# Transposes of x from its first piece, small transposes behind the eighth k-step, 32 taps ahead of the sample's softmax

**Profiler page.** How to read it: one execution, slowest core, us unless ns; L and a number is a source line. 1 busy time by engine, 2 the same in 40 slices (tenths; PEclk the granted TensorE clock), 3 DMA queues, 4 the chain that set the end, 5 groups by cost and what they waited for, 6 DMA issues and landing times.

```text
span 1784.6 us, 27443 instructions
## 1 busy us (share of the span) xinstructions
PE 1646.4 (92%) x10024; PEld 1511.8 (85%) x10024; DVE 1116.6 (63%) x1846; ACT 655.4 (37%) x1427; POOL 789.2 (44%) x438
## 2 busy tenths in 40 slices
PE   5689999999888999788998799999999999999998
PEld 5588899898325777578997799999999999999997
DVE  5835799997756788448666844554554553554466
ACT  5435666772215654322344333213213113113123
POOL 1241134235999886086420144434434434434441
PEclk9799999998888999789998899999999999999999
DMA  7121112232750000434330011111111111111112
GB/s 277 59 73 47 48 52 67 61 95 72 220 158 1 1 1 1 131 104 127 89 95 13 24 48 60 48 49 48 48 49 48 37 48 47 48 48 48 48 40 101
DMA packets 150753, 119.59 MB, mean 67 GB/s; under 512 B 11140, under 2 KB 132220, under 8 KB 150354
## 3 DMA queue, kind: packets, MB, share of 16 engines
q1 hardware_dynamic: 140469, 111.15, 20.5%
q10 hardware_dynamic: 10157, 6.67, 1.2%
HBM read 102.46 MB, written 16.00 MB: 66 GB/s over the span
## 4 chain that ended last, share of the span: by engine, by line
PE 58%; issue 5%; DVE 3%; POOL 2%; ACT 2%; DMA 0%; DVEq 0%; POOLq 0%; ACTq 0%
PE ps L2072 45%; PE ps L2064 3%; PE ps L2418 3%; PE ps L2400 3%; PE ps L2706 1%; POOL w_lo L791 1%; PE ps L2437 1%; POOL w_hi L789 1%; DVE c_h L1828 0%; DMA w_raw<-in_w_o 0%; PE ps L2554 0%; PE ps L2453 0%; PE ps L2520 0%; PE ps L2545 0%; PE ps L2498 0%
## 5 line engine op out<-in xcount | busy, mean ns | idle before, releaser
L2072 PE MATMUL ps<-h_hi,w_hi 128*128 128x344 f32 (+3 forms) x1784 | 581.6, 326 | 27.9 <-DVE xT L1796 9.9
L2072 PE MATMUL ps<-h_lo,w_hi 128*128 128x344 f32 (+3 forms) x1784 | 575.1, 322 | 0.0
L2072 PE MATMUL ps<-h_hi,w_lo 128*128 128x344 f32 (+3 forms) x1784 | 575.0, 322 | 0.0
L789 POOL TENSOR_SCALAR w_hi<-w_raw 128x1024 fp32r<-128x1024 f32 (+1 forms) x125 | 140.4, 1123 | 842.8 <-PE ps L2072 707.2
L2072 PEld LDWEIGHTS ps<-h_hi,w_hi 128*128 128x128 f32 (+1 forms) x1784 | 338.5, 190 | 36.8 <-DVE xT L1796 13.5
L791 POOL TENSOR_TENSOR w_lo<-w_raw,w_hi 128x1024 fp32r<-128x1024 f32 (+1 forms) x125 | 336.0, 2688 | 10.4
L2072 PEld LDWEIGHTS ps<-h_lo,w_hi 128*128 128x128 f32 (+1 forms) x1784 | 338.3, 190 | 2.7
L2072 PEld LDWEIGHTS ps<-h_hi,w_lo 128*128 128x128 f32 (+1 forms) x1784 | 338.3, 190 | 0.4
L1999 DVE TENSOR_TENSOR xT<-xT,ps 128x344 f32<-128x344 f32 x240 | 123.0, 513 | 151.2 <-PE ps L2072 150.3
L1980 DVE SCALAR_TENSOR_TENSOR up_conv<-up,fw,up_conv 128x1024 f32<-128x1024 f32 x44 | 61.2, 1392 | 207.4 <-ACT upl L1405 207.4
L2072 PE MATMUL ps<-g_hi,w_hi 128*128 128x344 f32 (+2 forms) x528 | 169.0, 320 | 3.2 <-DVE xT L1999 3.2
(11 more groups left out here) (377 smaller groups left out, 2695.4 us busy)
## 6 DMA issues: line engine op xcount, KB each, us to landing
w_raw<-in_w_up SPq DMA_DIRECT2D x44, 512.0 KB, 3.8
w_raw<-in_w_in SPq DMA_DIRECT2D x24, 512.0 KB, 3.8
w_raw<-in_w_o SPq DMA_DIRECT2D x24, 512.0 KB, 3.8
w_raw<-in_w_down SPq DMA_DIRECT2D x22, 512.0 KB, 3.7
s_k_page<-in_cache_k SPq DMA_DIRECT2D x32, 256.0 KB, 2.9
s_v_pages<-in_cache_v SPq DMA_DIRECT2D x32, 256.0 KB, 3.0
x_spill<-xT SPq DMA_DIRECT2D x1, 4128.0 KB, 13.7
x_tok<-in_x_prompt SPq DMA_DIRECT2D x4, 1024.0 KB, 6.8
```

The costliest lines, as they stand in the source:

```text
L789: pool.tensor_scalar(view(wh), view(wr), 1.0, 0.0, ALU.mult, ALU.add).then_inc(w_hi, 1)
L2072: mm = pe.matmul(out, view(w)[:, k, m0:m0 + m], x(k), start=(k == 0 and q == 0), stop=(k == ktiles - 1 and q == 2))
```

**Timings so far.**

| | before |
|---|---|
| median of 3 runs | 1793.38 us (1786.88 to 1798.42) |
| profiled execution: its time, its span | 1786.44 us, 1784.6 us |
| TensorE busy | 1646.4 us (92%) |
| VectorE busy | 1116.6 us (63%) |
| ScalarE busy | 655.4 us (37%) |
| GpSimd busy | 789.2 us (44%) |
| longest waits of TensorE in all | 12.1 us for the last parameter vector, 11.7 us for a toeplitz copy of ScalarE |

**Computes.**

```python
h = rmsnorm(x, lw['norm_mix'])
q, k, v, qi, ki, wi, glu = split(h @ lw['w_in'])
a = attn_fn(q, k, v, qi, ki, wi)               # top-k by an indexer, then softmax; prompt and sample
u = glu[..., :512] * sigmoid(glu[..., 512:])
u_ext = concatenate([conv_prev, u], axis=1)
c = silu(layernorm(causal_dwconv(u_ext, conv_dw, conv_db), ...))   # depthwise, 31 taps
x = x + concatenate([a, c], axis=-1) @ lw['w_o']
x = x + mem_attend(rmsnorm(x, ...), w_cq, mem_k, mem_v, w_co)      # 256 memory tokens
# then a convolved, gated FFN and a last rmsnorm
```

**Patch.** Four things move. (1) The identity's load counts to the first piece of x, and TensorE transposes each piece as it lands; the parameter vectors are transposed ahead of the thirteenth group of transposes. (2) The transposes of the convolution and FFN weights and of the FFN cache, and the toeplitz rows, all stand behind the eighth k-step; ScalarE's copies of them stand among its copies of the normalised halves. (3) The first two memory turns follow there; the other two take their place at unit 6. (4) 32 taps instead of 6 stand ahead of the sample's softmax, 28 instead of 30 behind it, and every item of the loop has one tap, where those of the last three blocks had two.

```diff
@@ -222,7 +222,7 @@
 LAST_RES = 6 + 48 + 24 * (NG - 1)
 Y_CHUNK = (0, 0, 0, 1, 1, 1, 2, 2, 2)
 POOL_FIRST = 36
-TAPS_SAMPLE, TAPS_IN = (6, 30), (1, 1, 1, 1, 1, 2, 2, 2)
+TAPS_SAMPLE, TAPS_IN = (32, 28), (1, 1, 1, 1, 1, 1, 1, 1)
 N_TAPS = 4 * CW
 assert sum(TAPS_SAMPLE) + NH * sum(TAPS_IN) == N_TAPS
 POOL_AFTER_NB = {2: 1, 3: 1, 4: 2, 5: 2, 6: 3, 7: 4}
@@ -653,7 +653,7 @@
             sp.dma_start(xs[:, 2 * p:2 * p + 2, :], A["x_prompt"][0, 2 * p * P:2 * (p + 1) * P, :].rearrange("(t p) d -> p t d", p=P)).then_inc(x_in[p], 16)
 
         x_tiles(0)
-        sp.dma_start(ident[:, :], A["c_ident"]).then_inc(par_in, 16)
+        sp.dma_start(ident[:, :], A["c_ident"]).then_inc(x_in[0], 16)
         x_tiles(1)
         for i, n in enumerate(("norm_mix", "norm_mem_q", "norm_mem_kv", "norm_ffn")):
             sp.dma_start(prm[8 * i:8 * i + 8, :], A[n][0].rearrange("(r c) -> r c", c=P)).then_inc(par_in, 16)
@@ -889,9 +889,10 @@
     def _(act):
         self_ = Chain(act, act_self)
 
-        act.wait_ge(par_t, 1)
-        act.activation(vec[:, :], ps[:, 7, 0:52], ACT.Copy).then_inc(par_c, 1)
         for n in range(0, 2 * NB, 2):
+            if n == 14:
+                act.wait_ge(par_t, 1)
+                act.activation(vec[:, :], ps[:, 7, 0:52], ACT.Copy).then_inc(par_c, 1)
             act.wait_ge(xt_t, n + 1)
             act.activation(xT[:, 0:4, n // 2 * P:(n // 2 + 1) * P],
                            ps[:, n % 4, :].rearrange("p (k n) -> p k n", k=4), ACT.Copy).then_inc(xt_c, 1)
@@ -906,16 +907,10 @@
             if k >= 2:
                 act.wait_ge(n_acc, k - 1)
             act.activation(nsq[k % 2][:, :], xT[:, k, :], ACT.Square).then_inc(n_sq, 1)
-        act.wait_ge(par_t, 2)
-        act.activation(cw[:, :], ps[:, 7, 64:64 + CW * CT], ACT.Copy)
-        act.activation(fw[:, :, :], ps[:, 6, 0:4 * 2 * FT].rearrange("p (j c) -> p j c", j=4), ACT.Copy).then_inc(par_c, 1)
         for c in range(3):
             cols = slice(c * CH, (c + 1) * CH)
             act.wait_ge(n_var, c + 1)
             act.activation(nr[:, cols], nr[:, cols], ACT.Sqrt).then_inc(n_rstd, 1)
-        act.wait_ge(par_t, 3)
-        act.activation(cf[:, 0:5, :, :], ps[:, 7, 0:5 * 88].rearrange("p (b j c) -> p b j c", b=5, j=2), ACT.Copy)
-        act.activation(cf[:, 5:8, :, :], ps[:, 6, 0:3 * 88].rearrange("p (b j c) -> p b j c", b=3, j=2), ACT.Copy).then_inc(par_c, 1)
 
         def toep_rows(g):
             act.wait_ge(par_t, 4 + g)
@@ -923,7 +918,15 @@
                            ACT.Copy).then_inc(par_c, 1)
 
         for k in range(KT):
-            if k == KT - 2:
+            if k == 4:
+                act.wait_ge(par_t, 2)
+                act.activation(cw[:, :], ps[:, 7, 64:64 + CW * CT], ACT.Copy)
+                act.activation(fw[:, :, :], ps[:, 6, 0:4 * 2 * FT].rearrange("p (j c) -> p j c", j=4), ACT.Copy).then_inc(par_c, 1)
+            if k == 5:
+                act.wait_ge(par_t, 3)
+                act.activation(cf[:, 0:5, :, :], ps[:, 7, 0:5 * 88].rearrange("p (b j c) -> p b j c", b=5, j=2), ACT.Copy)
+                act.activation(cf[:, 5:8, :, :], ps[:, 6, 0:3 * 88].rearrange("p (b j c) -> p b j c", b=3, j=2), ACT.Copy).then_inc(par_c, 1)
+            if k == 6:
                 toep_rows(0)
                 toep_rows(1)
             act.wait_ge(n_h, k + 1)
@@ -935,14 +938,20 @@
         act.wait_ge(ones_ok, 3)
         act.dma_start(toep_d, tst[:, :, :].rearrange("p h i -> p (h i)")).then_inc(toep_out, 16)
 
+        def mem_rows(n):
+            act.wait_ge(mt_t, n + 1)
+            t, g = divmod(n, 2)
+            act.activation(memT[:, 4 * g:4 * g + 4, t * P:(t + 1) * P],
+                           ps[:, 6 + n % 2, :].rearrange("p (k n) -> p k n", k=4), ACT.Copy).then_inc(mt_c, 1)
+
         def mem_in_turn(i):
 
+            if i == 2:
+                mem_rows(0)
+                mem_rows(1)
             if i == 5:
-                for n in range(4):
-                    act.wait_ge(mt_t, n + 1)
-                    t, g = divmod(n, 2)
-                    act.activation(memT[:, 4 * g:4 * g + 4, t * P:(t + 1) * P],
-                                   ps[:, 6 + n % 2, :].rearrange("p (k n) -> p k n", k=4), ACT.Copy).then_inc(mt_c, 1)
+                mem_rows(2)
+                mem_rows(3)
                 act.wait_ge(mt_c, 4)
                 act.activation(msq[:, :, :], memT[:, :, :], ACT.Square).then_inc(m_act, 1)
                 act.wait_ge(toep_out, 16)
@@ -1791,7 +1800,7 @@
         def residual(n, p, m):
             u = UNIT["wo" if n == 1 else "co", p, m]
             if n == 1 and m == 0:
-                dve.wait_ge(x_in[p], 32)
+                dve.wait_ge(x_in[p], 48 if p == 0 else 32)
             dve.wait_ge(g_done, MID0 + u + 1)
             dve.tensor_tensor(xT[:, m, chunk(PP[p])], xT[:, m, chunk(PP[p])], ps[:, 6 + u % 2, 0:width(PP[p])], ALU.add).then_inc(res_c, 1)
             if m:
@@ -2075,13 +2084,14 @@
                     after(k)
             return mm
 
-        pe.wait_ge(par_in, 16 * 9)
-        tr(ps[:, 7, 0:52], prm[:, :]).then_inc(par_t, 1)
         for n in range(2 * NB + 1):
             t, g = divmod(n, 2)
+            if n == 12:
+                pe.wait_ge(par_in, 16 * 8)
+                tr(ps[:, 7, 0:52], prm[:, :]).then_inc(par_t, 1)
             if n < 2 * NB:
                 if n % 4 == 0:
-                    pe.wait_ge(x_in[t // 2], 16 if t < 6 else 32)
+                    pe.wait_ge(x_in[t // 2], 16 if 2 <= t < 6 else 32)
                 if n >= 4:
                     pe.wait_ge(xt_d if g else xt_c, n // 2 - 1)
                 for q in range(4):
@@ -2103,36 +2113,34 @@
 
         def beside(k):
 
-            if k == 0:
-                pe.wait_ge(par2_in, 16 * 11)
-                pe.wait_ge(par_c, 1)
-                tr(ps[:, 7, 64:64 + CW * CT], cwr[:, :])
-                for j in range(4):
-                    mm = tr(ps[:, 6, j * 2 * FT:(j + 1) * 2 * FT], fwr[:, j, :])
-                mm.then_inc(par_t, 1)
             if k == 3:
                 pe.wait_ge(n_acc, KT)
-                pe.wait_ge(par_c, 2)
+                pe.wait_ge(par_c, 1)
                 pe.wait_ge(ones_ok, 1)
                 norm_sum(0)
                 norm_sum(1)
             if k == 4:
                 pe.wait_ge(n_var, 1)
                 norm_sum(2)
-            if k == 5:
+            if k == 7:
                 pe.wait_ge(n_var, 3)
+                pe.wait_ge(par2_in, 16 * 11)
+                tr(ps[:, 7, 64:64 + CW * CT], cwr[:, :])
+                for j in range(4):
+                    mm = tr(ps[:, 6, j * 2 * FT:(j + 1) * 2 * FT], fwr[:, j, :])
+                mm.then_inc(par_t, 1)
+                pe.wait_ge(par_c, 2)
                 for b in range(DB):
                     mm = tr(ps[:, 7 if b < 5 else 6, b % 5 * 88:b % 5 * 88 + 88], cfr[:, b, :])
                 mm.then_inc(par_t, 1)
-            if k == 6:
                 pe.wait_ge(rbx_ok, 1)
                 pe.wait_ge(par_c, 3)
-                toep_rows(0)
-                toep_rows(1)
-            if k == 7:
-                for g in (2, 3):
-                    pe.wait_ge(par_c, 2 + g)
+                for g in range(4):
+                    if g >= 2:
+                        pe.wait_ge(par_c, 2 + g)
                     toep_rows(g)
+                for n in range(2):
+                    mem_turn(n)
 
         def gemm_raw():
 
@@ -2158,8 +2166,9 @@
             t, g = divmod(n, 2)
             if n == 0:
                 pe.wait_ge(mem_in, 16)
-                pe.wait_ge(par_c, 7)
-            if n >= 2:
+            if n < 2:
+                pe.wait_ge(par_c, 6 + n)
+            else:
                 pe.wait_ge(mt_c, n - 1)
             for q in range(4):
                 mm = tr(ps[:, 6 + n % 2, q * P:(q + 1) * P], mtok[:, t, (4 * g + q) * P:(4 * g + q + 1) * P])
@@ -2178,9 +2187,6 @@
         def mem_between(x):
 
             if x == 6:
-                mem_turn(0)
-                mem_turn(1)
-            if x == 7:
                 mem_turn(2)
                 mem_turn(3)
             if x == 8:
```

**Outcome.** The edit saved 0.66% of the run time.

| | before | after the change |
|---|---|---|
| median of 18 runs each | 1797.87 us (1786.88 to 1805.82) | 1784.43 us (1778.67 to 1791.99) |
| ratio | | 0.9934, 95% interval 0.9918 to 0.995 |
| profiled execution: its time, its span | 1786.44 us, 1784.6 us | 1779.27 us, 1777.5 us |
| VectorE busy | 1116.6 us | 1124.9 us |
| TensorE busy | 1646.4 us | 1648.5 us |

The kernel became faster by 0.66%, some 12 us (1797.87 times 0.0066; 9 to 15 by the interval). The predicted 1789 us with its range of 1779 to 1796 holds the time, within 1%; the gain is three times the 4 us that were counted. The profiled execution before is quicker than all 18 of these runs, the one after the third quickest of its 18; their spans differ by 7.1 us.

What follows compares the result with a forecast made beforehand. Bounds: a VectorE chain in the first 80 us, TensorE and ScalarE around the sample's softmax, TensorE in the attention loop. Gains of 2 (front), 1 (transposes, memory turns), 0 (added taps) and 1 us (late items) sum to 4: 1789 us, range 1779 to 1796.

Steps and rivals of the forecast that it cites:

- the 4 us that were counted: Whole kernel: the forecast gain, from 2 us at the front, 1 for transposes and memory turns, 1 for late-item taps.
- x transposed 5 us earlier: Front: x's transposes end near 16 instead of 21.6 us; some 3 of 5 us go beside GpSimd's weight splits, leaving 2.
- The small transposes and memory turns: Behind the eighth step: small transposes fill a TensorE idle gap, two of four memory turns leave the dense projection: 1 us.
- The 26 taps: Before the sample's softmax: 26 more taps take 20.5 us of VectorE's 26.83 us idle time and cost nothing.
- The feared stretching beside GpSimd: Before the softmax: 26 taps take 50 us, overrun the gap by some 24, about 1814 us; slower by over 1%: 0.04.
- the taps were put at 1 us: Attention loop: one tap less in 24 late items, 18 us of VectorE's work, but TensorE is busy: 1 us.

**Why the time fell inside the range, and by three times the gain forecast.**

The time lies inside the range because the range was wide (14 us below the old median of 1793.38 to 3 above); the sum behind it, 4 us, left out most of the gain. That part is luck.

**The main cause is one tap at the end of the attention loop** (a tap is one multiply-add of the convolution on VectorE, 0.75 us). Behind the last item VectorE had two taps to do ahead of the copy that TensorE waits for. With two, TensorE stood idle 1.71 us, its granted clock was 0.61 over the next stretch (1.2 GHz for most of it), and the matmuls that take 1.90 us took 3.2 and more; with one, it stood idle 0.92 us and kept 2.4 GHz. From the last item's add to the layer norm's first low half it is 42.0 us with two taps and 36.7 with one. With that single tap moved away in the old kernel the whole kernel took 1790.87 us beside 1798.07 (a ratio of 0.995, 0.9926 to 0.9974), and the stretch 36.5 us; with every other tap moved and that one kept, 1797.98 us and 41.9. In all traces here the stretch is 41.9 or 42.0 us after the longer wait and 36.5 to 37.7 after the shorter. The Trainium skill, in "TensorE: Matmul & The Clock Gate", Part 1, has the clock at 1.2 GHz when the engine has been idle and at 2.4 when it has been busy. The trace agrees on the two levels: 16 such matmuls took 1.90 or 1.97 us at a granted clock of 1.00 and 3.64 us at 0.50.

**The second cause is the memory turns** (a turn is four transposes of memory tokens on TensorE). Two of four left the dense projection for an idle gap. That took eight transposes (1.03 us) off TensorE's path, and a wait of 2.66 us for the memory's sum of squares, which those transposes start. TensorE reached that sum 3.2 us earlier although the dense projection began 0.6 us later. With the turns put back the wait was there again (2.65 us) and the ratio was 0.9967 instead of 0.9934, with intervals that just overlap; the whole front without the moved taps gave 0.9971 (5.2 us, 1.6 to 8.8).

Point by point:

- *The forecast had x transposed 5 us earlier, 3 of them lost beside GpSimd, 2 left.* The mechanism was right, the loss was put too small. The last copy of x came 4.4 us earlier (16.65 instead of 21.04). Three VectorE operations then took 6.96 instead of 3.27 us, a loss of 3.7; the norm lost another 1.0 on TensorE, whose first sums ran at a granted clock of 0.50 instead of 0.77 and took 2.66 instead of 1.75 us (2.66 in all four kernels with the new front, 1.42 to 1.75 in all four with the old). The normalised halves began 0.3 us later than before. With the transposes held back again the changed kernel took 1783.18 us, a ratio of 0.9933 beside 0.9934; the three operations took 3.27 us again, and the slow sums stayed. The Trainium skill, in "SBUF — State Buffer", "Who interferes with whom", has a VectorE instruction with two inputs in SBUF contend with a GpSimd instruction that reads SBUF, and one with a single SBUF input outside the two-port modes not. The trace agrees: the split, two inputs in SBUF, went from 1.29 to 3.40 us; a tap, whose other operand lies in PSUM, kept 0.79 us beside a GpSimd busy 25.63 of 27 us. A copy with one input in SBUF went from 0.69 to 1.53 us all the same; no run here shows whether it ran in a two-port mode.
- *The small transposes and memory turns were to bring 1 us.* This term was mis-sized: 1 us is the time of eight transposes (1.03) and holds nothing of the wait for the operation that they feed. It measured some 3 us at that point of the trace.
- *The 26 taps were to fit into the idle gap before the softmax.* Right: VectorE's idle time there fell from 26.83 to 6.54 us. The feared stretching beside GpSimd, which would have given 1814 us, did not occur.
- *TensorE is busy 33.94 of 34 us in the late items, so the taps were put at 1 us.* Here the step failed. The share was read for the items alone, where it held well enough: with the taps moved alone they shortened by 2.3 us from block 4 on. It wasn't carried on to the loop's end, where no further item covers VectorE and its taps stand in front of TensorE. That is 5.3 us.

By stage the two profiled executions give 2.9 us until the sample's scores, 2.2 in the items and 5.3 at the loop's end: 10.4 us, inside the 9 to 15 of the times. The 2.9 is the weak one of the three, since kernels with the same old front differ by up to 7.7 us at that point. Of the 10.4, 7.1 are left at the end of that pair. Everything behind the layer norm's first low half took 1029.2 us before and 1032.5 after; in the six further kernels, which don't differ there, it took 1031.8 to 1034.6, so this loss isn't the change's.

What stays open: what the earlier transposes are worth, since 1.0 us of them reached the normalised halves in one pair of traces and the times, whose interval spans several us, show nothing; what moving the small transposes and toeplitz rows is worth apart from the memory turns; why the way to the sample's scores differs by 7 us between executions of the same code up to there; and what lies between the two lengths of TensorE's wait, since no run had one between 0.92 and 1.71 us.

**What to carry to other kernels.**

An engine with time to spare in a loop can still set the end of it: look at the first wait behind the last iteration, and take filler work (here the taps) out of that iteration. A short wait can cost several times its length when TensorE's clock falls behind it, so price it by the matmuls that follow. When a chain is started earlier, ask what it then runs beside: here 3.7 of 4.4 us were lost beside GpSimd, which before had all but finished when the chain began.

**What the runs showed of the hardware.**

At the end of the loop, behind a stretch at 2.4 GHz, TensorE's wait of 1.71 us was followed by matmuls at half speed in all three traces that have it, and the wait of 0.92 us in none of five. On VectorE a split of 1.29 us took 3.40 us beside a GpSimd subtraction, which itself took 2.70 instead of 2.35: both engines lose.
